# Stick-breaking attention turned round: queries on partitions, key sums by a backward scan on VectorE

**Trace summary.** How to read it: one execution, slowest core, us unless ns; L and a number is a source line. 1 busy time by engine, 2 the same in 40 slices (tenths; PEclk the granted TensorE clock), 3 DMA queues, 4 the chain that set the end, 5 groups by cost and what they waited for, 6 DMA issues and landing times.

```text
span 3281.4 us, 35513 instructions
## 1 busy us (share of the span) xinstructions
PE 3009.6 (92%) x13882; PEld 2446.4 (75%) x13882; DVE 1776.3 (54%) x1774; ACT 1236.8 (38%) x1951; POOL 1052.0 (32%) x418
## 2 busy tenths in 40 slices
PE   5888899999989999999989999999988899989996
PEld 4666668888768888888767787777766677777785
DVE  4888863111352444343478646777744666665533
ACT  3666650000232111010143324677743456555521
POOL 3111124444434444444435133211223221121242
PEclk9999999999999999999999999999999999999998
DMA  2000021111211111111111312200021200000231
GB/s 100 20 26 33 26 85 50 52 45 52 90 32 52 45 52 45 52 45 52 58 45 45 129 52 68 84 20 20 20 84 39 84 26 33 26 26 26 78 109 64
DMA packets 42567, 171.59 MB, mean 52 GB/s; under 512 B 4464, under 2 KB 5488, under 8 KB 41392
## 3 DMA queue, kind: packets, MB, share of 16 engines
q1 hardware_dynamic: 32976, 119.90, 11.3%
q10 hardware_dynamic: 9440, 49.55, 3.9%
HBM read 143.74 MB, written 25.69 MB: 52 GB/s over the span
## 4 chain that ended last, share of the span: by engine, by line
PE 72%; DVE 11%; issue 10%; ACT 5%; POOL 1%; DMA 0%; ACTq 0%; SPq 0%; DVEq 0%; POOLq 0%
PE ps L513 45%; PE ps L1141 5%; PE ps L904 3%; PE aux L1032 3%; PE ps L694 2%; PE ps L967 2%; PE ps L1016 2%; PE ob L1058 1%; PE aux L723 1%; PE ob L1061 1%; DVE eb L2029 1%; PE ob L1059 1%; PE ps L714 1%; DVE pw_l L1876 1%; DVE zb L2007 1%
## 5 line engine op out<-in xcount | busy, mean ns | idle before, releaser
L456 POOL TENSOR_TENSOR wh<-raw,con 128x1024 fp32r<-128x1024 f32 x203 | 492.1, 2424 | 2159.2 <-PE ps L513 936.1
L458 POOL TENSOR_TENSOR wl<-raw,wh 128x1024 fp32r<-128x1024 f32 x203 | 552.1, 2720 | 15.9
L513 PE MATMUL ps<-hh,wh 128*128 128x512 f32 x1344 | 422.4, 396 | 25.3 <-POOL wl L458 15.2
L513 PE MATMUL ps<-hl,wh 128*128 128x512 f32 x1344 | 419.1, 393 | 0.0
L513 PE MATMUL ps<-hh,wl 128*128 128x512 f32 x1344 | 418.4, 393 | 0.0
L513 PEld LDWEIGHTS ps<-hh,wh 128*128 128x128 f32 x1344 | 255.3, 191 | 82.0 <-POOL wl L458 16.9
L513 PEld LDWEIGHTS ps<-hl,wh 128*128 128x128 f32 x1344 | 256.1, 191 | 54.2
L513 PEld LDWEIGHTS ps<-hh,wl 128*128 128x128 f32 x1344 | 255.4, 190 | 53.8
L1876 DVE TENSOR_TENSOR px_l<-px,px_h 128x512 fp32r<-128x512 f32 (+3 forms) x288 | 205.3, 714 | 121.4 <-ACT px_h L1690 119.4
L1393 ACT ACTIVATE ff<-fr 128x1024 f32<-128x1024 f32 x32 | 34.0, 1061 | 553.6 <-DVE fr L2120 553.6
L2131 DVE TENSOR_TENSOR y_t<-y_t,ps 128x1024 f32<-128x1024 f32 x120 | 146.4, 1220 | 173.0 <-PE ps L513 173.0
(11 more groups left out here) (441 smaller groups left out, 6490.3 us busy)
## 6 DMA issues: line engine op xcount, KB each, us to landing
raw<-wall SPq DMA_DIRECT2D x211, 512.0 KB, 3.5
spill_x<-x_t ACTq DMA_DIRECT2D x2, 4096.0 KB, 11.1
xold_t<-spill_x ACTq DMA_DIRECT2D x2, 4096.0 KB, 13.2
x_t<-xt SPq DMA_DIRECT2D x8, 512.0 KB, 9.8
spill_o<-op ACTq DMA_DIRECT2D x4, 1024.0 KB, 3.9
o_all<-spill_o ACTq DMA_DIRECT2D x2, 2048.0 KB, 13.0
x_t<-xt ACTq DMA_DIRECT2D x1, 4096.0 KB, 12.9
spill_out<-ot ACTq DMA_DIRECT2D x8, 512.0 KB, 2.6
```

The lines of the kernel that those rows point to most:

```text
L456: pool.tensor_tensor(wh[:, s, :, :], raw[:, s, :, :], ones.unsqueeze(1).broadcast_to([P, KT, P]), ALU.mult).then_inc(w_high, 1)
L458: pool.tensor_tensor(wl[:, s, :, :], raw[:, s, :, :], wh[:, s, :, :].bitcast(F32), ALU.subtract).then_inc(w_split, 1)
L513: m = pe.matmul(ps[:, w, a:b], lw[:, sl, k, :], r[:, i, a:b], start=(i == 0 and j == 0), stop=(i == len(ks) - 1 and j == 2))
```

**Timings so far.**

| | before |
|---|---|
| median of 3 runs | 3287.08 us (3281.28 to 3287.86) |
| span of the profiled execution | 3281.4 us |
| PE, PEld busy | 92%, 75% |
| DVE, ACT, POOL busy | 54%, 38%, 32% |
| mean granted TensorE clock | 0.970 |
| attention units, first \|z\| to last \|z\| (47 steps) | 82.2 to 451.9 us |
| last products with the values start | 469.4 us |
| VectorE's wait in 85 to 460 us for the sums of TensorE | 28.8 us |
| TensorE's wait there for the low part of the weights (matmuls) | 20.3 us |

**Reference program.**

```python
def stick_breaking_attention(q, k, v):
    ...
    def block(args):
        qb, start = args
        z = jnp.einsum('bhqd,bhkd->bhqk', qb.astype(jnp.float32), kf) * scale
        q_pos = start + jnp.arange(Q_BLOCK, dtype=jnp.int32)
        causal = key_pos[None, :] < q_pos[:, None]
        log_beta = jax.nn.log_sigmoid(z)
        log_keep = jnp.where(causal, log_beta - z, 0.0)
        between = lax.cumsum(log_keep, axis=3, reverse=True) - log_keep
        w = jnp.where(causal, jnp.exp(log_beta + between), 0.0)
        return jnp.einsum('bhqk,bhkd->bhqd', w, vf)
```

**Modification.** Queries now lie on partitions and keys along the free axis. A unit is one block of 128 queries against all keys up to its own: both heads together for the query blocks 0 to 3, one head at a time for 4 to 7, which again makes 12 units a pair. The causal mask is a matmul that adds a large negative number to the logits. ScalarE writes |z|, max(z,0), the exponential and the logarithm; a scan of VectorE that runs backward along the keys adds max(z,0) to the logarithm and sums; VectorE subtracts the scan from z in PSUM, and ScalarE takes the exponential. The float32 weights are then transposed by TensorE in tiles of up to four 128x128 blocks, split from PSUM into high and low parts, and multiplied with the values in matmuls of 128 columns. The matmuls with the triangular matrices, the split of sp, the copy of z out of PSUM and the masks on VectorE are gone. The logits are in two alternating PSUM slots. Blank lines and the declarations of semaphores are left out below.

```diff
@@ -43,8 +43,7 @@
 UNITS = 27
-C_ID, C_ONE, C_TRI, C_REST = 0, 128, 256, 384
-C_MASK01, C_CAP, C_NEG = 512, 768, 1024
+C_ID, C_ONE, C_CUT, C_NEG = 0, 128, 256, 1024
 C_HEAD = 1536
 C_INV, C_OFF, C_SIGN, C_SHIFT = 1548, 1549, 1550, 1551
 C_EPS = 1552
...
@@ -157,12 +155,11 @@
     vts = [at(u, f"vt{u}", [P, S], F32) for u in (6, 16)]
     op = at(0, "op", [P, 2, S], F32R)
     op_h, op_l = op[:, 0, :], op[:, 1, :]
-    zb = [at(18 + i, f"zb{i}", [P, 2, HALF], F32) for i in range(3)]
-    pw_l = [at(18 + i, f"pw_l{i}", [P, 2, HALF], F32R) for i in range(3)]
-    eb = [at(21 + i, f"eb{i}", [P, 2, HALF], F32) for i in range(3)]
-    sp_l = [at(21 + i, f"sp_l{i}", [P, 2, HALF], F32R) for i in range(3)]
-    sp_h = [at(24 + i, f"sp_h{i}", [P, 2, HALF], F32R) for i in range(2)]
-    pw_h = at(26, "pw_h", [P, 2, HALF], F32R)
+    eb = [at(18 + i, f"eb{i}", [P, S], F32) for i in range(2)]
+    rb = [at(20 + i, f"rb{i}", [P, S], F32) for i in range(2)]
+    wb = [at(22 + i, f"wb{i}", [P, S], F32) for i in range(2)]
+    pw_h = [at(24, f"pw_h{i}", [P, HALF], F32R, 2048 * i) for i in range(2)]
+    pw_l = [at(25, f"pw_l{i}", [P, HALF], F32R, 2048 * i) for i in range(2)]
     o_all = at(0, "o_all", [P, 2, 4, S], F32R)
     o_h, o_l = o_all[:, 0, :, :], o_all[:, 1, :, :]
...
@@ -244,6 +241,7 @@
     row = aux[:, :, :].rearrange("p a b -> p (a b)")
     ob = ctx.enter_context(nc.psum_tensor("ob", [P, 2, HALF], F32))
     row_x = ob[:, :, :].rearrange("p a b -> p (a b)")
+    zs = (ps[:, 0, :], row)
...
@@ -306,31 +304,56 @@
     SB_UNITS = []
     for pair in range(SB_PAIRS):
-        for chunk in range(2):
-            for kb in range(4 * chunk + 3, -1, -1):
-                first = min(max(kb * P - chunk * HALF, 0), HALF - 256)
-                SB_UNITS.append((pair, chunk, kb, first, HALF - first))
+        SB_UNITS += [(pair, qi, (0, 1)) for qi in range(4)]
+        SB_UNITS += [(pair, qi, (h,)) for qi in range(4, 8) for h in range(2)]
     NU = len(SB_UNITS)
+    PER_PAIR = NU // SB_PAIRS
+    SB_TILES, FIRST_TILE = [], []
+    for u, (pair, qi, heads) in enumerate(SB_UNITS):
+        FIRST_TILE.append(len(SB_TILES))
+        blocks = [(h, kb) for h in heads for kb in range(qi + 1)]
+        SB_TILES += [(u, blocks[i:i + 4]) for i in range(0, len(blocks), 4)]
+    FIRST_TILE.append(len(SB_TILES))
+    def sb_tiles(u):
+        return range(FIRST_TILE[u], FIRST_TILE[u + 1]) if 0 <= u < NU else range(0)
+    def sb_columns(u):
+        _, qi, heads = SB_UNITS[u]
+        return [(h, HALF * i, (qi + 1) * P) for i, h in enumerate(heads)]
+    def sb_view(u, row):
+        _, qi, heads = SB_UNITS[u]
+        if len(heads) == 1:
+            return row[:, 0:(qi + 1) * P]
+        return row.rearrange("p (h k) -> p h k", h=2)[:, :, 0:(qi + 1) * P]
+    def group_of(u):
+        pair, qi, _ = SB_UNITS[u]
+        return 4 * pair + qi // 2
+    def last_of_group(u):
+        return 0 <= u < NU and (u == NU - 1 or group_of(u + 1) != group_of(u))
     SB_PIECES = {0: ("vt", 0, 8), 1: ("q", 0, 2), 2: ("q", 2, 4), 3: ("q", 4, 6), 4: ("q", 6, 8), 5: ("k", 0, 2),
                  6: ("k", 2, 4), 7: ("k", 4, 6), 8: ("k", 6, 8), 9: ("v", 0, 3), 10: ("v", 3, 6), 11: ("v", 6, 8)}
-    Z_SLOT, PIECE_SLOT = 0, 1
+    PIECE_SLOT, TURN, OUT = 1, 0, 1
     def sb_piece(step):
-        pair, u = divmod(step, NU // SB_PAIRS)
+        pair, u = divmod(step, PER_PAIR)
         if pair < SB_PAIRS and u in SB_PIECES:
             piece, a, b = SB_PIECES[u]
             pair += piece != "vt"
             if 0 < pair < SB_PAIRS or (pair == SB_PAIRS and piece != "vt"):
                 return piece, a, b, pair, 4 * (pair - 1) + ("q", "k", "v", "vt").index(piece)
         return None, 0, 0, 0, 0
-    def first_of_chunk(u):
-        return SB_UNITS[u][2] == 4 * SB_UNITS[u][1] + 3
     MEM_STEPS, MEM_SLOT, MEM_TURN, FOX_SLOT = 16, 0, 1, 1
     A_PIECES = ["cq0", "cq1", "cq2", "ckv0", "ckv1"] + [f"gate{m}" for m in range(5)]
...
@@ -700,52 +723,49 @@
                 m.then_inc(piece_done, 1)
         def logits(u):
-            pair, chunk, kb, first, n = SB_UNITS[u]
-            if u > 0:
-                pe.wait_ge(z_free, u)
-                if u % (NU // SB_PAIRS) == 0:
-                    pe.wait_ge(piece_free, 4 * (pair - 1) + 2)
-            k, q = ks[pair % 2], pads[pair % 2]
-            for h in range(2):
-                for j, (a, b) in enumerate(((0, 0), (1, 0), (0, 1))):
-                    q0 = chunk * HALF + first
-                    m = pe.matmul(ps[:, Z_SLOT, h * HALF:h * HALF + n], k[a][:, kb * P:(kb + 1) * P],
-                                  q[b][:, h, q0:q0 + n], start=(j == 0), stop=(j == 2))
+            pair, qi, _ = SB_UNITS[u]
+            if u >= 2:
+                pe.wait_ge(d_ready, u - 1)
+            if u > 0 and u % PER_PAIR == 0:
+                pe.wait_ge(piece_free, 4 * (pair - 1) + 2)
+            k, q, z = ks[pair % 2], pads[pair % 2], zs[u % 2]
+            for h, at_, n in sb_columns(u):
+                for j, (a, b) in enumerate(((0, 0), (0, 1), (1, 0))):
+                    for c in range(0, n, HALF):
+                        e = min(c + HALF, n)
+                        pe.matmul(z[:, at_ + c:at_ + e], q[a][:, h, qi * P:(qi + 1) * P], k[b][:, c:e],
+                                  start=(j == 0), stop=(j == 2 and e < n), skip_group_check=True)
+                m = pe.matmul(z[:, at_ + n - P:at_ + n], id_r[:, :], cut_r[:, :], start=False, stop=True, skip_group_check=True)
             m.then_inc(z_done, 1)
-        def suffix(u, tri):
-            first, n = SB_UNITS[u][3:]
-            for h in range(2):
-                for r in (sp_h[u % 2], sp_l[u % 3]):
-                    m = pe.matmul(aux[:, h, first:first + n], tri[:, :], r[:, h, 0:n],
-                                  start=False, stop=True, skip_group_check=True)
-            return m
-        def clear(banks):
-            for h in range(2):
-                m = pe.matmul(banks[:, h, :], zero_r[:, :], neg_flat, start=True, stop=True, skip_group_check=True)
-            return m
-        def av(u):
-            pair, chunk, kb, first, n = SB_UNITS[u]
-            pe.wait_ge(pwl_ready, u + 1)
-            if first_of_chunk(u):
-                if t.now("chunks") > 0:
-                    pe.wait_ge(o_ready, t.now("chunks"))
-                t.take("chunks")
-                if chunk == 0 and pair > 0:
+        def turn(t_):
+            u, blocks = SB_TILES[t_]
+            pe.wait_ge(pw_ready, u + 1)
+            if t_ > 0:
+                pe.wait_ge(pwl_ready, t_)
+            for j, (h, kb) in enumerate(blocks):
+                at_ = HALF * SB_UNITS[u][2].index(h) + kb * P
+                m = pe.transpose(ob[:, TURN, j * P:(j + 1) * P], wb[u % 2][:, at_:at_ + P], ident)
+            m.then_inc(tr_done, 1)
+        def av(t_):
+            u, blocks = SB_TILES[t_]
+            pair, qi, _ = SB_UNITS[u]
+            pe.wait_ge(pwl_ready, t_ + 1)
+            if u == 0 or group_of(u) != group_of(u - 1):
+                if u > 0 and t_ == FIRST_TILE[u]:
+                    pe.wait_ge(o_ready, group_of(u))
+                if qi == 0 and pair > 0:
                     pe.wait_ge(piece_free, 4 * pair)
-                clear(ob)
             v = vs[pair % 2]
-            for h in range(2):
-                for a, r in ((0, pw_h), (1, pw_h), (0, pw_l[u % 3])):
-                    m = pe.matmul(ob[0:64, h, first:first + n], v[a][:, kb, h * 64:(h + 1) * 64], r[:, h, 0:n],
-                                  start=False, stop=True, skip_group_check=True)
+            for j, (h, kb) in enumerate(blocks):
+                at_ = 256 * h + qi % 2 * P
+                for i, (a, r) in enumerate(((0, pw_h), (1, pw_h), (0, pw_l))):
+                    m = pe.matmul(ob[0:64, OUT, at_:at_ + P], v[a][:, kb, h * 64:(h + 1) * 64], r[t_ % 2][:, j * P:(j + 1) * P],
+                                  start=(kb == 0 and i == 0), stop=(kb == qi and i == 2), skip_group_check=True)
             m.then_inc(av_done, 1)
         two_products(hh, hl, ready, begun=False)
...
@@ -755,30 +775,30 @@
             evacuated(w)
         pe.wait_ge(pads_ready, 2)
         logits(0)
-        clear(aux)
-        for step in range(NU + 3):
-            if step >= 3:
-                av(step - 3)
-            if 2 <= step < NU + 1:
-                u = step - 2
-                pe.wait_ge(d_ready, u + 1)
-                if first_of_chunk(u + 1):
-                    clear(aux).then_inc(rest_done, 1)
-                else:
-                    suffix(u, rest_r).then_inc(rest_done, 1)
-            sb_part(step)
-            if step + 1 < NU:
-                logits(step + 1)
-            if 1 <= step <= NU:
-                pe.wait_ge(spl_ready, step)
-                suffix(step - 1, tri_r).then_inc(tri_done, 1)
-        pe.wait_ge(z_free, NU)
+        for step in range(NU + 2):
+            tiles = sb_tiles(step - 2)
+            for n, t_ in enumerate(tiles):
+                turn(t_)
```

(167 more changed lines are left out.)

**Effect.** New time over old: 0.9836, so faster.

The changed kernel takes 3232.03 us (median of 4 runs, 3230.19 to 3241.43) against 3287.47 us for the kernel before, a ratio of 0.9836 with a 95% interval of 0.9820 to 0.9851: about 54 us or 1.6% faster. The profiled execution has a span of 3228.4 us, 53.0 us shorter.

A forecast was written before the change was run, and what follows sets the result against it. The prediction took VectorE as closest to a bound in the old stage; TensorE's near 70 us plus hand-overs gave 82 us a pair against 94.4, 12 us less four times, about 48 us: 3240 us, range 3208 to 3275.

The forecast's parts named there:

- VectorE comes closest to a bound: Old attention stage: VectorE, busy 87.3 of 100 us, is nearest a limit, with TensorE's waits for it.
- about 1.2 us for each VectorE operation of 1024 columns: Attention stage: cost of each VectorE operation removed: copy of z, split of sp, maximum and masks.
- VectorE takes 55 us a pair in the changed kernel: New attention stage: scan, subtraction and two low parts, 4.9 us per 1024 columns, plus output and projections.
- TensorE loses 17 us a pair and gains transposes and more costly value products, near 70 us in sum: New attention stage: triangular products go; 72 transposes add 6.5 us, value products cost 17 against 13, projections keep 33.
- The 216 value matmuls of 128 columns: New attention stage: value products on TensorE at 0.08 us each, 17 us against 13.
- 82 us a pair, with 1 us of hand-over a step: New attention stage: TensorE's near 70 us plus new hand-overs of perhaps 1 us a step.
- ScalarE would be level with TensorE: New attention stage: ScalarE stays near 68 us and TensorE's sum is near 70 us a pair.
- the 68 us of the prediction: Attention stage: ScalarE, busy 68.4 of 100 us, swaps a copy for max(z,0) and stays near 68 us.
- All of the gain reaches the end: Whole kernel: the stage's gain of about 48 us lies on the path, since the rest follows this stage.
- The way to a slower kernel, a scan with reversed operands at double cost: New attention stage: a scan at twice 2.28 us gives 99 us a pair, about 3305 us; chance of slower 0.10.

**Why the prediction was right on the time and incomplete on the cause.**

The forecast was 3240 us, with 3208 to 3275; the measured time is 3232 us, 1.6% less than before. The direction, the stage and the new pace were right. The account of what had held the old stage was not. It did not enter the number, since the gain was forecast as the measured old pace less a new pace counted up from TensorE's work.

**Main cause.** Two limits lay close together in the old stage, and the change lowered both. One is a closed chain between VectorE and ScalarE: subtraction and cap, exponential, logarithm, maximum and mask, low part of the weights, next subtraction. These operations sum to 299 of 375 us in the trace; hand-overs and, in 21 of 47 steps, a wait for TensorE's sums (28.8 us) come to them. The other is TensorE's own work, which the change cut by an estimated 12 us for each of the four pairs of heads, 48 us in all.

The runs show that neither cut alone gives the gain. With 43.5 us of TensorE's projections left out, the old kernel was 13 us faster. With the new order, but 43.5 us of projections added again, the kernel took 3275.4 us, 11 us less than the old one. The change has both and gains 54 us. That the chain exists and where it runs is shown by two cuts of about 46 us each on VectorE in the old kernel: the masks and caps, which lie on it, gave 20 us, and the split of the softplus, which lies beside it, gave nothing (ratio 0.9997, 0.9982 to 1.0011). ScalarE's part in the chain is read from the trace and the order of the instructions; no run changed it. In the changed kernel the triangular sums, masks, caps and the maximum are gone, and its steps go at TensorE's pace: the 43.5 us added there cost 43 us.

**"VectorE comes closest to a bound", by its busy time of 87 of 100 us: the wrong measure.** The prediction counted the copy of z, the split of the softplus, the maximum and the masks alike. By the runs the split of the softplus was worth nothing and the masks and caps 20 us. What counts is the place in the order of the instructions: an operation that VectorE does while ScalarE still computes the logarithm it needs next is free.

**A term was missing: GpSimd.** The prediction took about 1.2 us for each VectorE operation of 1024 columns. In the kernel before, the low part of the weights took 1.82 us on average, and up to 3.42 us when GpSimd split a weight slab beside it; some 45 us of VectorE's time in the stage were such waiting. With the splits cut to an eighth the old kernel was 24 us faster (ratio 0.9928, 0.9908 to 0.9949). In the changed kernel VectorE's two-input operations in the attention have one input in PSUM, except the scan, and its low part takes 0.68 us for 512 columns each time. Leaving out the masks did not remove these waits: in that run the low parts of the weights stood beside the splits instead, and took 10 us longer. How the 54 us divide among chain, collisions and TensorE isn't settled, as no run took one from the changed kernel alone and the cuts depend on each other.

The page SBUF — State Buffer of the Trainium skill, section "SBUF: two separate sides", says that a VectorE operation with two SBUF inputs and a GpSimd operation that reads SBUF exclude each other on a shared pair of ports for the whole instruction. The trace agrees: with both inputs in SBUF 1.22 us became 3.41 us, and in the changed kernel a subtraction of 896 columns with one input in PSUM kept its 1.09 us beside a split that was under way.

**VectorE takes 55 us a pair in the changed kernel: near, somewhat too large.** It is busy for 57.6 of 94.5 us, some 49 us of a pair's 80.8.

**TensorE loses 17 us a pair and gains transposes and more costly value products, near 70 us in sum: right, one term too large.** The 216 value matmuls of 128 columns were put at 0.08 us each, 17 us; they follow every 0.06 us, 13 us, no more than before. Transposes take 0.09 us as forecast. TensorE's own work is then some 66 us a pair, not 70.

**82 us a pair, with 1 us of hand-over a step: near, in part by luck.** Measured are 80.8 us. TensorE's work was put 4 us too high and the rest 3 us too low, 12 us against 14 to 15. Of this rest the trace shows some 8 us a pair as TensorE's waits, most of it in front of the transposes for the low part of the tile before, and for the pair's new q and k. The other 6 us, among them what the clock of 0.98 costs, are not accounted for. That ScalarE would be level with TensorE was too much. It is busy for 72 of 94.5 us, some 62 us a pair; the 68 us of the prediction had been read from a stretch of 100 us and are 65 us in a pair of 94.4.

**All of the gain reaches the end: right.** The stage is 53.4 us shorter and the kernel 53.0 us in the profiled executions, with 52.4 us of it already there at the convolution.

**The way to a slower kernel, a scan with reversed operands at double cost, did not come.** It takes 2.28 us for 1024 columns, as the forward one. The closed chain behind it is real: two more operations of 1.2 us in each of VectorE's steps made the changed kernel 92 us slower, 3322 us, with VectorE busy for only 73 of 94.5 us.

**What to carry to other kernels.**

Before counting what a busy engine loses, follow the order of its instructions round the pipeline and ask which of them stand between a release and the next wait: 46 us off that chain were worth nothing, as much on it 20 us. When two limits lie close, a cut of either shows little: 13 us for TensorE's work alone and 11 us for the new order alone, 54 us for both. So test on the old and on the new kernel: take filler work from TensorE in the one (a third came back) and add it to the other (all of it came back). Where a third engine streams through SBUF beside the chain, look at the longest instance of each operation and not only its mean, and let one operand of VectorE come from PSUM if it can.

**What the runs showed of the hardware.**

A scan over 1024 columns costs 2.28 us forward and backward, about 1.9 times the 1.22 us of a plain operation of two inputs. The page DVE: opcode table, instruction layouts, handler registers and perf-mode slots of the Trainium skill, section "Datapath and trigger behaviour", says that the built-in scan runs at half throughput, and the trace agrees.

Where a split of GpSimd began while a longer scan was under way in the changed kernel, GpSimd lost. Timeline of the kernel after:

```profile
305.24 2.02 DVE L2028 TENSOR_TENSOR_SCAN eb<-rb,eb 128x896 f32<-128x896 f32 x1
...
305.95 3.50 POOL L479 TENSOR_TENSOR wh<-raw,con 128x1024 fp32r<-128x1024 f32 x1 [21.95 <-PE ps L717]
...
307.28 1.09 DVE L2034 TENSOR_TENSOR wb<-ps,eb 128x896 f32<-128x896 f32 x1
...
309.53 2.39 POOL L481 TENSOR_TENSOR wl<-raw,wh 128x1024 fp32r<-128x1024 f32 x1
```

The scan was under way when GpSimd's operation began, and it kept its 2.02 us, the mean of its shape; GpSimd took 3.50 us instead of 2.4. In the stage this happened seven times, and GpSimd's operation then took 2.56 to 3.50 us. Once it was the other way round: two scans of 256 columns, begun at 86.60 us while a split from 84.71 to 87.11 us was under way, took 3.80 us together instead of 1.26. Which of the two came first decided who paid.
